# Key/value stage of a hybrid decoder layer: x arrives with the model dimension on the partitions, through a casting GpSimd DMA, and its squares come from x times itself on TensorE

## The chip, the cores and the metric

The kernel runs on the eight cores of one Trainium2 chip. Cores 0 to 3 work on the first batch element, cores 4 to 7 on the second. Each core owns 16 of the 64 blocks of 128 tokens of its element, and needs the keys and values of all 8192 tokens, which it computes for itself. The metric is the time of the slowest core in device microseconds, as the median of several runs. Engines are called by their short names: PE (TensorE), DVE (VectorE), ACT (ScalarE), POOL (GpSimd), SP (SyncE, which here only issues DMAs).

## The reference, cut to what matters

```python
h = rms_norm(x, g_in)
proj = h @ w_in
c_q, c_kv, k_pe, z_a, cb, cc, cx, z_c = split(proj)        # 256, 128, 64, 5 x 512 columns
kv = (rms_norm(c_kv, g_ckv) @ w_ukv).reshape(B, S, 4, 256)
k_nope, v = kv[..., :128], kv[..., 128:]
k = concatenate([k_nope, k_pe for every head])              # 192 wide
k = rms_norm(k, g_k)                                        # then rotary on the last 64
```

Here rms_norm(x, g) is x / sqrt(mean(x*x) + 1e-6) * g over the last axis. x is (2, 8192, 1024) in f32. Attention, the gated convolution, the output projection and the embedding gate follow, and the change does not touch them.

## The kernel before, in words

All instructions are written out by a scheduler (lines 44 to 181) that keeps one list for each engine in program order and derives the semaphore waits from the tiles that a step reads and writes. An engine works strictly down its list. So what stands ahead of a step in the program on the same engine also holds that step up. A PSUM bank also counts its readers as users, and banks are named by number (bk[0] to bk[7]).

The stages of a core, in order:

1. Setup (lines 397 to 504). SP issues three tiles of x, then 16 small constants, then weights. DVE builds the sine and cosine tables of the keys (rope_tables, line 439): one chain of steps for the sine and one for the cosine, each with buffers u and ni of its own, each ended by a Sin on ACT (line 463). Then DVE scales the 192 key/value columns of w_in by g_in (line 494), rounds w_ukv to w_uk and w_uv (lines 498 and 499), and PE transposes w_ukv's key part (line 501), from which Aabs comes.
2. The key/value stage (lines 543 to 689). 16 groups of 512 tokens, each in three parts: a front, a back a and a back b. Round r issues the front of group r, the back a of group r - 1 and the back b of group r - 2 in lockstep: run_pipelined (line 226) takes one step of each generator in turn, and starts back a one pass after the front and back b one pass after back a.
   - Front (lines 568 to 593), for each of four tiles of 128 tokens: ACT squares x with a running sum (ssqx), DVE casts x to bf16 (xb), PE transposes the eight chunks, DVE evicts them to xTg. A tile of x is loaded three tiles ahead by SP (line 565, 512 KB), into one of three buffers xt.
   - Back a (lines 595 to 631): 32 matmuls with w_kv (192 columns, banks 2 and 3), ACT's Ln and Exp for 1/rms of x, four scaled evictions to cst on ACT, DVE's squares of cst (scr) and two reductions (ssqc, ssqp), Ln and Exp (rstdc), two DVE products (vtmp, Vp), four transposes of Vp on PE, ACT's copy to KcT, and one weight job.
   - Back b (lines 633 to 674): the rotary part of the key on POOL (krg, ra, rb, krd); four matmuls of KcT with w_uk (512 columns, banks 4 and 5 in turn), each squared by ACT into sqk; DVE's reduction of sqk (ssqkn, 2048 elements for each token row) and an addition; Ln and Exp (rstdk); four transposes of krd, ACT's copy to KrT, and one weight job.
   - A weight job (lines 532 to 541) scales a half of 128 rows of w_in on DVE (1504 columns, for even jobs in two instructions) and has SP load the half after the next into the same buffer. There are 18 jobs in two buffers (wst, wst_b); the first two loads are issued ahead of the stage.
3. A barrier over all engines (line 691), after which the stage's memory is given to other tiles.
4. Four times the work on four own blocks (from line 739): load and transpose x, for the first also the tables of the queries (line 770, by the same rope_tables), query projections, convolution, attention, output.

The order of one pass through the generators is what the prediction follows. The loop that sets it:

```python
    for r in range(NG_KV + 2):
        gens = []
        if r < NG_KV:
            gens.append(kv_front(r))
        if 0 <= r - 1 < NG_KV:
            gens.append(kv_back_a(r - 1))
        if 0 <= r - 2 < NG_KV:
            gens.append(kv_back_b(r - 2))
        run_pipelined(gens, skew=0, maxlive=3)
```

Of the kernel before, what the change touches and what calls it, by code (L numbers as in the profile page):

```python
# [6 lines left out]
F32 = mybir.dt.float32  # L7
# [8 lines left out]
EPS = 1e-6  # L16
# [232 lines left out]
def build_program(debug=False, limit=None, ng_kv=16, n_m=4):  # L249
# [7 lines left out]
    din("x_kv", [8192, 1024])  # L257
    din("x_own", [16, 128, 1024])
# [13 lines left out]
    din("w_uq", [256, 768])  # L272
    din("g_ckv", [128])
    din("w_ukv", [128, 1024])
# [13 lines left out]
    def bkb(i):  # L288
        return bk[i].h[:].bitcast(BF16)
# [22 lines left out]
    gqk_pp = A("gqk_pp", [128, 1], F32)  # L312
    g_ckv_b = A("g_ckv_b", [128, 128], F32)
    g_kr_b = A("g_kr_b", [128, 64], F32)
# [20 lines left out]
    sl_x = [S.slot("x%d" % i) for i in range(4)]  # L335
    for t_ in range(NXT):
        S.dma(lambda e, t_=t_: e.dma_start(out=xt[t_][:], in_=D["x_kv"][t_ * 128:(t_ + 1) * 128, :]), sl_x[t_],
              (), [xt[t_]])
    sl_w = S.slot("wst")
# [51 lines left out]
    def rstd_from(ssq_ap, out_ap, n, reads, writes, bias_t=None):  # L391
# [47 lines left out]
    def rope_tables(pos_i, ntile, cos_t, sin_t):  # L439
# [56 lines left out]
    S.dma(lambda e: e.dma_start(out=wst[:, 0:1024], in_=D["w_ukv"]), sl_w, (), [wst])  # L496
    wukv = wst[:, 0:1024].rearrange("p (h n) -> p h n", h=4)
    cp("dve", w_uk[:], wukv[:, :, 0:128], [wst], [w_uk])
    cp("dve", w_uv[:], wukv[:, :, 128:256], [wst], [w_uv])
    for h in range(4):  # L500
        S.op("pe", lambda e, h=h: e.transpose(out=bk[1].h[:, h * 128:(h + 1) * 128], in_=wukv[:, h, 0:128],
                                             identity=idf[:]), [wst, idf], [bk[1]], sig=(h == 3))
    ts("dve", Aabs[:].rearrange("p h n -> p (h n)"), bk[1].h[:, :], gqk_pp[:], None, ALU.mult, None,
# [38 lines left out]

    xb = [A("xb0", [128, 1024], BF16), A("xb1", [128, 1024], BF16)]
    sqj1 = A("sqj", [128, 1024], BF16)
    sqjs = [sqj1, sqj1]
    xTg = [A("xTg0", [128, 8, 512], BF16), A("xTg1", [128, 8, 512], BF16)]
    ssqx = [A("ssqx0", [128, 4], F32), A("ssqx1", [128, 4], F32)]
    rstdx = [A("rstdx0", [128, 4], F32), A("rstdx1", [128, 4], F32)]
    csts = [A("cst0", [128, 4, 192], F32), A("cst1", [128, 4, 192], F32)]
    scr = A("scr", [128, 768], F32)  # L550
    sqk = A("sqk", [128, 4, 512], BF16)
    ssqc = A("ssqc", [128, 4], F32)
    ssqps = [A("ssqp0", [128, 4], F32), A("ssqp1", [128, 4], F32)]
    rstdc = A("rstdc", [128, 4], F32)
    vtmp = A("vtmp", [128, 4, 128], F32)
    ssqkn = A("ssqkn", [128, 4, 4], F32)
# [4 lines left out]
    NG_KV = ng_kv  # L561
    NT = 4 * NG_KV

    def ld_x(t):
        S.dma(lambda e: e.dma_start(out=xt[t % NXT][:], in_=D["x_kv"][t * 128:(t + 1) * 128, :]), sl_x[t % NXT],
              (), [xt[t % NXT]])

    def f_sc(t):
        G, tq, tp = t // 4, t % 4, t % 2
        gp = G % 2  # L570
        sqj = sqjs[tp]
        xt_ = xt[t % NXT]
        act(sqj[:], xt_[:], AF.Square, [xt_], [sqj, ssqx[gp]], accum=ssqx[gp][:, tq:tq + 1])
        cp("dve", xb[tp][:], xt_[:], [xt_], [xb[tp]])
        if t + NXT < NT:
            ld_x(t + NXT)

    def f_te(t):
        G, tq, tp = t // 4, t % 4, t % 2
        gp = G % 2  # L580
        ptr = bkb(tp).rearrange("p (c t) -> p c t", c=8)
        for c in range(8):
            tr(ptr[:, c, :], xb[tp][:, c * 128:(c + 1) * 128], idb[:], [xb[tp], idb], [bk[tp]], sig=(c == 7))
        cp("dve", xTg[gp][:, :, tq * 128:(tq + 1) * 128], ptr, [bk[tp]], [xTg[gp]])

    def kv_front(G):
        for tq in range(4):
            t = 4 * G + tq
            if t + 1 < NT:
                f_sc(t + 1)  # L590
            yield
            f_te(t)
            yield

    def kv_back_a(G):
        gp = G % 2
        cst = csts[gp]
        ssqp = ssqps[gp]
        for tq in range(4):
            pcv = bk[2 + tq // 2].h[:, (tq % 2) * 192:(tq % 2) * 192 + 192]  # L600
            for c in range(8):
                mm(pcv, xTg[gp][:, c, tq * 128:(tq + 1) * 128], w_kv[:, c, :], c == 0, c == 7,
                   [xTg[gp], w_kv], [bk[2 + tq // 2]], sig=(c == 7))
            if tq % 2:
# [3 lines left out]
        for tq in range(4):
            pcv = bk[2 + tq // 2].h[:, (tq % 2) * 192:(tq % 2) * 192 + 192]
            act(cst[:, tq, :], pcv, AF.Copy, [bk[2 + tq // 2], rstdx[gp]], [cst], scale=rstdx[gp][:, tq:tq + 1])  # L610
            if tq % 2:
# [522 lines left out]
def _host_inputs(x, p, positions, g_in, w_in, g_cq, w_uq, g_ckv, w_ukv, g_q, g_k, conv_w, g_oa, g_oc, w_o, w_pl,  # L1134
# [16 lines left out]
        conv_wT=f(f(conv_w)[0].reshape(3, 4, 128).transpose(2, 1, 0)),  # L1151
        w_in=f(w_in)[0], w_uq=f(w_uq)[0], g_ckv=f(g_ckv)[0], w_ukv=f(w_ukv)[0], g_q=f(g_q)[0], g_k=f(g_k)[0],
        w_o=f(w_o)[0], w_pl=f(w_pl)[0], w_plg=f(w_plg)[0],
    )
    in_maps, blocks_all = [], []
    for core in range(8):
# [10 lines left out]
        def mk(r, target):  # L1167
# [25 lines left out]
```

How the kernel before makes its waits and increments, by code:

```python
            def run(eng, lst):  # L154
                for waits, fn, inc in lst:
                    for s, v in waits:
                        eng.wait_ge(s, v)
                    if fn is not None:
                        ins = fn(eng)
                        if inc is not None:
                            ins.then_inc(inc[0], inc[1])
```

## Time and profile before

| | |
|---|---|
| Median of three runs | 1700.28 us (1697.98 to 1702.66) |
| The profiled execution: its span on the slowest core | 1698.3 us (the eight cores: 1692.3 to 1698.3) |
| The profiled execution: time around the span | not given by the page |
| Busy in the span: PE, DVE, ACT, POOL | 1101.1, 952.5, 964.3, 89.8 us |
| Key/value stage: first and last of the 16 reductions ssqkn start at | 100.3 and 333.8 us |
| First load of the stage after it is issued at | 338.2 us |

The page is of one execution on the slowest core. A line names a line of the kernel and the engine, then the tile that is written and the tiles that are read, with the buffers' numbers left out; several helpers issue the instructions, so most lines carry the number of a helper (349 for ACT's activations, 352 for DVE's and POOL's products, 379 for reductions, 382 for matmuls, 389 for transposes) and the tiles tell them apart. The chain of work that ended last is followed back from the last instruction, at each step to what released it. Idle time of an engine that is not on that chain costs nothing.

### The profile page before, as it was taken

The page shows a single profiled execution, that of the slowest core. Times are in us where ns is not written, and L with a number is a line of the kernel's source. Part 1 is how long each engine was busy: PE and PEld are TensorE (multiplying, and loading weights), DVE is VectorE, ACT ScalarE, POOL GpSimd, SP SyncE. Part 2 cuts the span into 40 slices and gives each one's busy share as a digit, 9 for nine tenths or more (in the row PEclk, how much of TensorE's full clock was granted, in tenths as well). Part 3 has the DMA queues.
Part 4 walks back from the last instruction along what each step waited for, and adds up shares of the span by engine and source line. Part 5 has one row for each costly group of instructions (what it writes and reads, how often), then busy time and mean ns, then how long its engine had stood idle before and what let it go on. Part 6 is the DMA issues. An engine that isn't in the chain of part 4 may idle for free.

```text
span 1698.3 us, 22578 instructions; the slowest of 8 cores (1692.3 to 1698.3 us)
## 1 busy us (share of the span) xinstructions
PE 1101.1 (65%) x5973; PEld 572.1 (34%) x6060; DVE 952.5 (56%) x1560; ACT 964.3 (57%) x1668; POOL 89.8 (5%) x144
## 2 busy tenths in 40 slices
PE   0254556454786743898674478887764488988775
PEld 0243445322443321444332242333332243333332
DVE  5476777546662326477332557777223657777632
ACT  0465577542583434388444437887444258988644
POOL 1023233300000000000000000000000000000000
PEclk9967677665887866899796789998886589999888
DMA  2556554010241110000012000000111000000011
GB/s 68 159 188 222 185 180 141 17 48 0 77 147 57 43 62 1 1 1 1 32 57 74 1 1 1 1 1 25 35 41 62 1 1 1 1 1 1 32 41 40
DMA packets 27148, 87.05 MB, mean 51 GB/s; under 512 B 4464, under 2 KB 7792, under 8 KB 27024
## 3 DMA queue, kind: packets, MB, share of 16 engines
q1 hardware_dynamic: 27024, 85.61, 15.1%
q8 instruction: 51, 0.84, 0.2%
q14 instruction: 73, 0.60, 0.1%
HBM read 77.21 MB, written 8.39 MB: 50 GB/s over the span
## 4 chain that ended last, share of the span: by engine, by line
DVE 31%; PE 27%; ACT 19%; issue 14%; DMA 6%; DVEq 1%; ACTq 1%; SPq 1%; POOL 0%; POOLq 0%
PE bk L382 24%; DVE racc L352 15%; ACT pt L349 5%; DMA xt<-x_kv 3%; PE bk L389 3%; ACT gt L349 2%; DMA xo<-x_own 2%; ACT e L349 2%; DVEq L157 1%; DVE ssqkn L379 1%; ACT sjk L349 1%; ACT x1b L349 1%; DVE sq L352 1%; ACT sj L349 1%; ACT sqj L349 1%
## 5 line engine op out<-in xcount | busy, mean ns | idle before, releaser
L349 ACT ACTIVATE pt<-bk,zerob,rstdk 128x512 bf16<-128x512 f32 (+3 forms) x640 | 432.5, 716 | 67.5 <-PE bk L382 22.9
L352 DVE TENSOR_TENSOR racc<-racc,pt 128x512 f32<-128x512 f32 (+3 forms) x624 | 380.6, 610 | 114.2 <-DVE racc L352 59.0
L382 PE MATMUL bk<-pt,Vp 128*128 128x512 bf16 (+3 forms) x629 | 221.5, 352 | 56.6 <-ACT pt L349 46.3
L382 PE MATMUL bk<-QrT,KrT 128*128 128x512 bf16 (+3 forms) x634 | 230.4, 363 | 1.7 <-issue 0.8
L382 PE MATMUL bk<-QpT,KcT 128*128 128x512 bf16 (+3 forms) x621 | 224.5, 362 | 4.9 <-ACT rbc L349 3.7
L382 PEld LDWEIGHTS bk<-pt,Vp 128*128 128x128 bf16 x640 | 62.4, 97 | 232.4 <-issue 224.6
L382 PE MATMUL bk<-xTh,w_own 128*128 128x260 bf16 (+1 forms) x768 | 122.1, 324 | 5.8 <-ACT ccs L367 4.2
L382 PEld LDWEIGHTS bk<-xTh,w_own 128*128 128x128 bf16 x768 | 78.6, 103 | 48.9 <-issue 9.0
L382 PE MATMUL bk<-w_o,idb 128*128 128x512 bf16 x244 | 87.7, 519 | 2.0 <-issue 1.8
L349 ACT ACTIVATE sqj<-xt 128x1024 bf16<-128x1024 f32 x64 | 67.3, 1052 | 34.4 <-DMA xt<-x_kv 30.9
L382 PEld LDWEIGHTS bk<-QrT,KrT 128*128 128x128 bf16 x640 | 63.7, 100 | 65.6 <-issue 9.8
L349 ACT ACTIVATE gt<-bk,zerob 128x512 f32<-128x512 f32 x32 | 22.0, 687 | 97.4 <-PE bk L382 89.3
L382 PEld LDWEIGHTS bk<-QpT,KcT 128*128 128x128 bf16 x640 | 64.8, 101 | 22.7 <-issue 17.5
L352 DVE TENSOR_TENSOR gt<-bk,gt 128x512 f32<-128x512 f32 x32 | 22.1, 692 | 89.1 <-ACT gt L349 89.1
L382 PE MATMUL bk<-w_kv,xTg 128*128 128x192 bf16 x512 | 68.8, 317 | 0.0
L368 DVE CAST xb<-xt 128x1024 bf16<-128x1024 f32 x64 | 45.7, 715 | 37.5 <-DMA xt<-x_kv 37.4
L382 PE MATMUL bk<-w_own,xTh 128*128 128x256 bf16 (+1 forms) x252 | 57.7, 399 | 13.0 <-DVE sza L352 7.3
L382 PE MATMUL bk<-w_plg,x1T 128*128 128x512 bf16 x248 | 64.3, 398 | 0.6 <-issue 0.2
L382 PEld LDWEIGHTS bk<-w_kv,xTg 128*128 128x128 bf16 x512 | 63.3, 130 | 3.5
L389 PE MATMUL bk<-idb,xob 128*128 128x128 bf16 x128 | 16.2, 307 | 73.6 <-DVE xob L356 73.6
L352 DVE TENSOR_TENSOR x<-bk,xr 128x512 f32<-128x512 f32 x32 | 22.1, 692 | 69.4 <-PE bk L382 69.4
L389 PE MATMUL bk<-idb,xb 128*128 128x128 bf16 x512 | 46.9, 246 | 21.6 <-DVE xb L368 20.9
(189 smaller groups left out, 1662.5 us busy)
## 6 DMA issues: line engine op xcount, KB each, us to landing
xt<-x_kv SPq DMA_DIRECT2D x64, 512.0 KB, 4.8
xo<-x_own SPq DMA_DIRECT2D x16, 512.0 KB, 4.3
xr<-x_own SPq DMA_DIRECT2D x16, 512.0 KB, 4.2
out_own<-outst SPq DMA_DIRECT2D x16, 512.0 KB, 3.0
wst<-w_in SPq DMA_DIRECT2D x8, 752.0 KB, 6.3
wst_b<-w_in SPq DMA_DIRECT2D x8, 752.0 KB, 5.4
wst<-w_o SPq DMA_DIRECT2D x8, 512.0 KB, 4.1
wst<-w_plg SPq DMA_DIRECT2D x8, 512.0 KB, 4.0
```

Source lines behind the costliest of these rows:

```text
L157: eng.wait_ge(s, v)
L349: return S.op("act", lambda e: e.activation(**kw), reads, writes, sig)
L352: return S.op(eng, lambda e: e.tensor_tensor(out=out_, in0=in0, in1=in1, op=op), reads, writes)
L368: return S.op(eng, lambda e: e.tensor_copy(out=out_, in_=in_), reads, writes)
L379: return S.op(eng, lambda e: e.tensor_reduce(out=out_, in_=in_, axis=AX.X, op=ALU.add), reads, writes)
L382: return S.op("pe", lambda e: e.matmul(out_, lhsT=lhsT, rhs=rhs, start=start, stop=stop), reads, writes, sig)
L389: return S.op("pe", lambda e: e.transpose(out=out_, in_=in_, identity=ident), reads, writes, sig)
```

## The change

- x comes as x_kvT [16, 128, 8, 512]: group, row within a chunk of the model dimension, chunk, token. POOL loads a whole group (2 MB in f32) with one DMA that casts to bf16, into one of three buffers xg. The first three loads are the first instructions of POOL; the load of group G + 3 is issued at the end of the front of group G.
- The front of a group has only matmuls and two copies left. For each tile of 128 tokens, 16 matmuls: eight of the x chunk with w_kv (192 columns, tiles 0 and 1 in bank 0, tiles 2 and 3 in bank 1), and between them eight of the same chunk with itself (128 columns, into bank 2 or 3), whose diagonal holds the sums of squares. After tiles 1 and 3 ACT copies 384 columns, unscaled, to cst, which has three buffers now.
- Back a no longer has matmuls with w_kv. DVE multiplies the bank with the identity (scg) and reduces it to ssqx, squares cst, reduces as before, and three small steps bring the norms of x and of c_kv into one tile st8, so that one Ln and one Exp serve both. The values take one product (Vp) and no longer g_ckv: that gain is multiplied into w_ukv in the setup (wukg). The square sums of k_pe are scaled by two small DVE steps at the end.
- Back b has one more product on POOL (krg times 1/rms of x), and reads sq8 in the place of ssqp.
- rope_tables releases u and ni after each of the two tables, so that the second table uses the memory of the first.
- SP no longer loads x for this stage. The constant g_ckv is loaded as one column.

```diff
-    NXT = 3
-    xt = [A("xt%d" % i, [128, 1024], F32) for i in range(NXT)]
+    NXG = 3
+    xg = [A("xg%d" % i, [128, 8, 512], BF16) for i in range(NXG)]
...
+    def ld_x(g):
+        S.dma(lambda e: e.dma_start(out=xg[g % NXG][:], in_=D["x_kvT"][g]), sl_x[g % NXG], (), [xg[g % NXG]], e="pool")
+
+    for g_ in range(NXG):
+        ld_x(g_)
...
         for tab, off, eng in ((sin_t, 0.0, "dve"), (cos_t, 0.25, "dve")):
+            mk2 = AR.mark()
...
             act(tab[:].rearrange("p a b -> p (a b)"), u[:], AF.Sin, [u, zerob], [tab], scale=SIN_SCALE, bias=zerob[:])
+            AR.release(mk2)
...
+    wukg = A("wukg", [128, 4, 256], F32)
+    ts("dve", wukg[:].rearrange("p h n -> p (h n)"), wst[:, 0:1024], g_ckv_pp[:], None, ALU.mult, None,
+       [wst, g_ckv_pp], [wukg])
+    cp("dve", w_uk[:], wukg[:, :, 0:128], [wukg], [w_uk])
...
     def kv_front(G):
+        x_ = xg[G % NXG]
+        bg = bk[2 + G % 2]
+        cst = csts[G % 3]
         for tq in range(4):
-            t = 4 * G + tq
-            if t + 1 < NT:
-                f_sc(t + 1)
-            yield
-            f_te(t)
-            yield
+            bp = bk[tq // 2]
+            pcv = bp.h[:, (tq % 2) * 192:(tq % 2) * 192 + 192]
+            pg = bg.h[:, tq * 128:(tq + 1) * 128]
+            for c in range(8):
+                xc = x_[:, c, tq * 128:(tq + 1) * 128]
+                mm(pcv, xc, w_kv[:, c, :], c == 0, c == 7, [x_, w_kv], [bp], sig=(c == 7))
+                mm(pg, xc, xc, c == 0, c == 7, [x_], [bg], sig=(c == 7))
+            if tq % 2:
+                cp("act", cst[:, tq - 1:tq + 1, :].rearrange("p a b -> p (a b)"), bp.h[:, 0:384], [bp], [cst])
+            yield
+            yield
+        if G + NXG < NG_KV:
+            ld_x(G + NXG)
 
     def kv_back_a(G):
...
+        cst, sq8, st8 = csts[G % 3], ssqcs[G % 2], st8s[G % 2]
+        bg = bk[2 + G % 2]
+        tt("dve", scg[:].rearrange("p (a b) -> p a b", a=4), bg.h[:, :].rearrange("p (a b) -> p a b", a=4),
+           bc(idf[:], 1, 4), ALU.mult, [bg, idf], [scg])
+        red(ssqx[:], scg[:].rearrange("p (a b) -> p a b", a=4), [scg], [ssqx])
         cstf = cst[:].rearrange("p a b -> p (a b)")
         tt("dve", scr[:], cstf, cstf, ALU.mult, [cst], [scr])
         yield
         scr3 = scr[:].rearrange("p (a b) -> p a b", a=4)
-        red(ssqc[:], scr3[:, :, 0:128], [scr], [ssqc])
-        red(ssqp[:], scr3[:, :, 128:192], [scr], [ssqp])
+        red(sq8[:, 0:4], scr3[:, :, 0:128], [scr], [sq8])
+        red(sq8[:, 4:8], scr3[:, :, 128:192], [scr], [sq8])
+        ts("dve", st8[:, 0:4], ssqx[:], 1.0 / 1024, EPS, ALU.mult, ALU.add, [ssqx], [st8])
+        ts("dve", ssqx[:], sq8[:, 0:4], 1.0 / 128, None, ALU.mult, None, [sq8], [ssqx])
+        stt("dve", st8[:, 4:8], st8[:, 0:4], EPS, ssqx[:], ALU.mult, ALU.add, [st8, ssqx], [st8])
         yield
-        rstd_from(ssqc[:], rstdc[:], 128, [ssqc], [rstdc])
+        act(st8[:], st8[:], AF.Ln, [st8, zerob], [st8], bias=zerob[:])
+        act(st8[:], st8[:], AF.Exp, [st8, zerob], [st8], scale=-0.5, bias=zerob[:])
         yield
-        tt("dve", vtmp[:], cst[:, :, 0:128], bc(rstdc[:], 2, 128), ALU.mult, [cst, rstdc], [vtmp])
-        yield
-        tt("dve", Vp[:, 4 * G:4 * G + 4, :], vtmp[:], bc(g_ckv_b[:], 1, 4), ALU.mult, [vtmp, g_ckv_b], [Vp])
+        tt("dve", Vp[:, 4 * G:4 * G + 4, :], cst[:, :, 0:128], bc(st8[:, 4:8], 2, 128), ALU.mult, [cst, st8], [Vp])
         yield
...
         cp("act", KcT[:, G * 512:(G + 1) * 512].rearrange("p (a b) -> p a b", a=4), ptv[:, 0:4, :], [bk[6]], [KcT])
+        tt("dve", sq8[:, 4:8], sq8[:, 4:8], st8[:, 0:4], ALU.mult, [sq8, st8], [sq8])
+        tt("dve", sq8[:, 4:8], sq8[:, 4:8], st8[:, 0:4], ALU.mult, [sq8, st8], [sq8])
         job_consume()
...
         tt("pool", krg[:], cst[:, :, 128:192], bc(g_kr_b[:], 1, 4), ALU.mult, [cst, g_kr_b], [krg])
+        tt("pool", krg[:], krg[:], bc(st8[:, 0:4], 2, 64), ALU.mult, [krg, st8], [krg])
...
-            x_kv=x[b],
+            x_kvT=xkvT[b],
```

## Rows read from the trace of the kernel before

**Rows 1.** The page's first line and its busy times.
```profile
span 1698.3 us, 22578 instructions; the slowest of 8 cores (1692.3 to 1698.3 us)
...
PE 1101.1 (65%) x5973; PEld 572.1 (34%) x6060; DVE 952.5 (56%) x1560; ACT 964.3 (57%) x1668; POOL 89.8 (5%) x144
```
**Rows 2.** Chain that ended last, 0 to 440 us: start us, us, what.
```profile
100.26 2.28 DVE ssqkn L379
...
106.23 6.93 DMA xt<-x_kv
...
240.67 2.27 DVE ssqkn L379
...
326.87 2.29 DVE ssqkn L379
333.79 2.30 DVE ssqkn L379
```
**Rows 3.** Timeline of late rounds: start us, us, engine, line, operation, tiles, shapes, count.
```profile
271.21 0.59 PE L389 MATMUL bk<-idb,Vp 128*128 128x128 bf16 x4 [2.53 <-DVE Vp L352]
...
272.02 1.06 PE L389 MATMUL bk<-idb,xb 128*128 128x128 bf16 x8
...
272.87 3.81 PE L382 MATMUL bk<-w_kv,xTg 128*128 128x192 bf16 x32
...
315.60 2.27 DVE L379 TENSOR_REDUCE ssqkn<-sqk 128x16 f32<-128x2048 bf16 x1
```
**Rows 4.** Groups by shape, 60 to 338 us: busy us, mean ns | idle before.
```profile
L349 ACT ACTIVATE sqk<-bk 128x512 bf16<-128x512 f32 x64 | 37.5, 586 | 1.9 <-PE bk L382 0.2
L379 DVE TENSOR_REDUCE ssqkn<-sqk 128x16 f32<-128x2048 bf16 x16 | 36.4, 2277 | 4.4 <-ACT sqk L349 4.4
...
L382 PE MATMUL bk<-w_uk,KcT 128*128 128x512 bf16 x49 | 21.5, 442 | 55.8 <-ACT sqk L349 55.2 <-ACT KcT L367 0.4
...
L352 DVE TENSOR_TENSOR scr<-cst 128x768 f32<-128x768 f32 x16 | 17.0, 1065 | 8.9 <-ACT cst L349 8.8
...
L352 DVE TENSOR_TENSOR Vp<-vtmp,g_ckv_b 128x512 bf16<-128x512 f32 x16 | 11.5, 720 | 1.7 <-DVE vtmp L352 0.2
...
L379 DVE TENSOR_REDUCE ssqc<-scr 128x4 f32<-128x512 f32 x16 | 10.8, 673 | 0.1
...
L356 DVE TENSOR_SCALAR w_own<-wst_b,g_in_pp 128x1504 bf16<-128x1504 f32 x8 | 8.3, 1041 | 0.0
...
L379 DVE TENSOR_REDUCE ssqp<-scr 128x4 f32<-128x256 f32 x16 | 6.5, 406 | 0.0
...
L349 ACT ACTIVATE rstdc<-ssqc,epsb 128x4 f32<-128x4 f32 x16 | 4.8, 297 | 22.3 <-DVE ssqc L379 22.3
...
L352 DVE TENSOR_TENSOR ssqkn<-ssqkn,ssqp 128x16 f32<-128x16 f32 x16 | 4.5, 280 | 0.7
```
**Rows 5.** Timeline of the setup.
```profile
1.07 1.34 SPq L337 DMA_DIRECT2D xt<-x_kv  x3
...
17.76 2.29 DVE L352 TENSOR_TENSOR ang<-posf,invf 128x2048 f32<-128x2048 f32 x1
...
31.80 1.22 DVE L358 TENSOR_SCALAR u<-ang 128x2048 f32<-128x2048 f32 x1
...
33.32 2.00 ACT L349 ACTIVATE sinK<-u,zerob 128x2048 f32<-128x2048 f32 x1
...
59.15 1.09 PE L501 MATMUL bk<-idf,wst 128*128 128x128 f32 x4 [9.63 <-DMA wst<-w_ukv]
```
**Rows 6.** Window of 20 us: busy by engine, PE clock, DMA share, GB/s.
```profile
180.00:200.00 20.00, 10.87 (x100) 8.81 (x99) 14.99 (x21) 13.04 (x31) 5.30 (x8) 0.74 0.64 237
```
**Rows 7.** Timeline of the query tables.
```profile
360.15 0.42 DVE L358 TENSOR_SCALAR u<-ang 128x512 f32<-128x512 f32 x1
...
361.60 0.72 ACT L349 ACTIVATE sinQ<-u,zerob 128x512 f32<-128x512 f32 x1
```
**Rows 8.** DMA issues, 60 to 340 us: KB each, median us to landing.
```profile
xt<-x_kv SPq DMA_DIRECT2D x61, 512.0 KB, 4.6
```

More of the change, by code:

```diff
@@ L272, in build_program @@
     din("w_uq", [256, 768])
-    din("g_ckv", [128])
+    din("g_ckv", [128, 1])
     din("w_ukv", [128, 1024])
@@ L312, in build_program @@
     gqk_pp = A("gqk_pp", [128, 1], F32)
-    g_ckv_b = A("g_ckv_b", [128, 128], F32)
+    g_ckv_pp = A("g_ckv_pp", [128, 1], F32)
     g_kr_b = A("g_kr_b", [128, 64], F32)
@@ L329, in build_program @@
     m_regionB = AR.mark()
-    NXT = 3
-    xt = [A("xt%d" % i, [128, 1024], F32) for i in range(NXT)]
+    NXG = 3
+    xg = [A("xg%d" % i, [128, 8, 512], BF16) for i in range(NXG)]
     sl_const = S.slot("const")
     sl_const2 = S.slot("const2")
[L335 to L338, printed above, removed]
+    sl_x = [S.slot("x%d" % i) for i in range(NXG)]
+    def ld_x(g):
+        S.dma(lambda e: e.dma_start(out=xg[g % NXG][:], in_=D["x_kvT"][g]), sl_x[g % NXG], (), [xg[g % NXG]], e="pool")
+    for g_ in range(NXG):
+        ld_x(g_)
     sl_w = S.slot("wst")
@@ L416, in build_program @@
         (lambda e: e.dma_start(out=gk_pp[:], in_=D["g_k"][0:128].rearrange("(p o) -> p o", o=1)), [gk_pp]),
-        (lambda e: e.dma_start(out=g_ckv_b[:], in_=D["g_ckv"].partition_broadcast(128)), [g_ckv_b]),
+        (lambda e: e.dma_start(out=g_ckv_pp[:], in_=D["g_ckv"]), [g_ckv_pp]),
         (lambda e: e.dma_start(out=g_kr_b[:], in_=D["g_k"][128:192].partition_broadcast(128)), [g_kr_b]),
@@ L496, in build_program @@
     S.dma(lambda e: e.dma_start(out=wst[:, 0:1024], in_=D["w_ukv"]), sl_w, (), [wst])
-    wukv = wst[:, 0:1024].rearrange("p (h n) -> p h n", h=4)
-    cp("dve", w_uk[:], wukv[:, :, 0:128], [wst], [w_uk])
-    cp("dve", w_uv[:], wukv[:, :, 128:256], [wst], [w_uv])
+    wukg = A("wukg", [128, 4, 256], F32)
+    ts("dve", wukg[:].rearrange("p h n -> p (h n)"), wst[:, 0:1024], g_ckv_pp[:], None, ALU.mult, None,
+       [wst, g_ckv_pp], [wukg])
+    cp("dve", w_uk[:], wukg[:, :, 0:128], [wukg], [w_uk])
+    cp("dve", w_uv[:], wukg[:, :, 128:256], [wukg], [w_uv])
     for h in range(4):
-        S.op("pe", lambda e, h=h: e.transpose(out=bk[1].h[:, h * 128:(h + 1) * 128], in_=wukv[:, h, 0:128],
-                                             identity=idf[:]), [wst, idf], [bk[1]], sig=(h == 3))
+        S.op("pe", lambda e, h=h: e.transpose(out=bk[1].h[:, h * 128:(h + 1) * 128], in_=wukg[:, h, 0:128],
+                                             identity=idf[:]), [wukg, idf], [bk[1]], sig=(h == 3))
     ts("dve", Aabs[:].rearrange("p h n -> p (h n)"), bk[1].h[:, :], gqk_pp[:], None, ALU.mult, None,
@@ L541, in job_consume @@
         job_issue()
[L543 to L549, printed above, removed]
+    csts = [A("cst%d" % i, [128, 4, 192], F32) for i in range(3)]
     scr = A("scr", [128, 768], F32)
+    scg = A("scg", [128, 512], F32)
     sqk = A("sqk", [128, 4, 512], BF16)
[L552 to L555, printed above, removed]
+    ssqx = A("ssqx", [128, 4], F32)
+    ssqcs = [A("ssqc0", [128, 8], F32), A("ssqc1", [128, 8], F32)]
+    st8s = [A("st80", [128, 8], F32), A("st81", [128, 8], F32)]
     ssqkn = A("ssqkn", [128, 4, 4], F32)
@@ L561, in build_program @@
     NG_KV = ng_kv
[L562 to L576, printed above, removed]
@@ L591, in kv_front @@
             yield
-            f_te(t)
             yield
+        if G + NXG < NG_KV:
+            ld_x(G + NXG)
     def kv_back_a(G):
[L596 to L604, printed above, removed]
-                yield
@@ L606, in kv_back_a @@
-        rstd_from(ssqx[gp][:], rstdx[gp][:], 1024, [ssqx[gp]], [rstdx[gp]])
-        yield
[L608 to L611, printed above, removed]
-                yield
+        cst, sq8, st8 = csts[G % 3], ssqcs[G % 2], st8s[G % 2]
+        bg = bk[2 + G % 2]
+        tt("dve", scg[:].rearrange("p (a b) -> p a b", a=4), bg.h[:, :].rearrange("p (a b) -> p a b", a=4),
+           bc(idf[:], 1, 4), ALU.mult, [bg, idf], [scg])
@@ L659, in kv_back_b @@
         yield
-        tt("dve", ssqkn[:], ssqkn[:], bc(ssqp[:], 2, 4), ALU.add, [ssqkn, ssqp], [ssqkn])
+        tt("dve", ssqkn[:], ssqkn[:], bc(sq8[:, 4:8], 2, 4), ALU.add, [ssqkn, sq8], [ssqkn])
         yield
@@ L1151, in _host_inputs @@
         conv_wT=f(f(conv_w)[0].reshape(3, 4, 128).transpose(2, 1, 0)),
-        w_in=f(w_in)[0], w_uq=f(w_uq)[0], g_ckv=f(g_ckv)[0], w_ukv=f(w_ukv)[0], g_q=f(g_q)[0], g_k=f(g_k)[0],
+        w_in=f(w_in)[0], w_uq=f(w_uq)[0], g_ckv=f(f(g_ckv)[0].reshape(128, 1)), w_ukv=f(w_ukv)[0], g_q=f(g_q)[0], g_k=f(g_k)[0],
         w_o=f(w_o)[0], w_pl=f(w_pl)[0], w_plg=f(w_plg)[0],
     )
+    xkvT = [f(x[b].reshape(16, 512, 8, 128).transpose(0, 3, 2, 1)) for b in range(2)]
     in_maps, blocks_all = [], []
```

15 lines of the change are left out of this document (2 added, 13 removed).

## The prediction

> **What bounds the kernel now.** I read the page's first lines, then the chain of work that ended last in order of time, then the groups of instructions in the key/value stage, then timelines of single rounds and of the setup. The profiled execution spans 1698.3 us [rows 1]; the page gives no other time for it, and the median of the three runs lies 2.0 us above. The sum below is made in microseconds of this span and laid on the median.
>
> The change touches only what lies ahead of the stage barrier and one small table after it. In the key/value stage each group of 512 tokens ends on one DVE reduction, the sum of squares of the keys ("ssqkn"). Sixteen of them mark the rounds. The chain shows the first at 100.26 us, the last at 333.79 [rows 2]: 233.5 us for fifteen intervals. The reader is to see two regimes in it. The first eight intervals, to 240.67, take 140.4 us, 17.6 each: here the w_in weights are loaded too, and the chain has one wait for x in each round, seven of them of 5.0 to 7.4 us. The two weight loads of a round stand on SP's queue ahead of the x tiles, and only three tiles of x have a buffer. In the next five intervals, to 315.60 [rows 3], no such wait stands in the chain, and a round takes 15.0 us. So the loads bound the early rounds, a chain across DVE, ACT and PE the later ones. ACT's squares of x, DVE's cast and DVE's eviction of the transposes are large in busy time, yet mostly stand in idle time of their engines.
>
> **The change, part by part.** *Removed:* 64 squares of x on ACT, 64 casts and 64 evictions on DVE, 512 transposes. *Added on PE:* 512 matmuls of 128 columns with x against itself. A transposing matmul took 1.06/8 = 0.13 us, a 192-column one 3.81/32 = 0.12 [rows 3], so PE work stays as it is: one tile is now one block of 8 x 0.12 + 8 x 0.13 = 2.0 us, four blocks 8.0 us for a group. *Added on DVE, per group:* the product with the identity (as Vp, 0.72) and its reduction (as ssqc, 0.67) and five small steps; one of the two 512-column products (0.72) goes.
>
> *The new round.* Steps are issued in a fixed interleaving, and every engine works in order. I therefore follow one round from DVE's first step until DVE is free for the same step again, with the means of [rows 4]:
> - DVE: product 0.72, reduction 0.67, squares of cst 1.07, reductions 0.67 and 0.41, three small steps at 0.28 (as the small addition): 4.38.
> - ACT Ln and Exp 0.60; DVE Vp 0.72: 5.70.
> - PE: transposes of Vp 0.59 [rows 3], the second key matmul 0.44, then the block of the group's last tile, 2.0, which the program puts in front of the later key matmuls: 8.73.
> - ACT, in its order: the copy of that block (384 columns; 512 take 0.59, I take 0.50), the copy to KcT and the second square at 0.59 each: 10.40. The copy to KcT now stands behind the last tile's copy, so it waits for PE's whole block. This is the new wait. Behind it queue the three later squares, and for those wait PE's fourth key matmul and DVE's reduction.
> - Fourth key matmul 0.44, fourth square 0.59, reduction 2.28, addition 0.28: 13.99.
> Handovers, near 0.1 us each where one step waits for another, less the overlap of neighbours on one engine, add some 0.6, an estimate: **14.6 us**. In eight rounds a weight job stands between that addition and the next round on DVE, 1.04 for 1504 columns and up to two instructions: 1.2. The other job of a round falls in DVE's idle time ahead of the long reduction; without that cover it would cost as much again. The bounds are 13.5 (blocks of 1.5 us, contention of the squares gone) and 16.0 (every handover in full, blocks of 2.3 us).
>
> Thirteen intervals have a front beside them: 13 x 14.6 + 8 x 1.2 = 199.4. The next has none (without block and copy about 12.0), and the last stays as it is, 333.79 - 326.87 = 6.9 [rows 2]. Together 218.3 against 233.5: **-15.2**.
>
> *The start.* Both sine tables now share one buffer, so the second, begun at 31.80, waits for ACT's sine, which ends at 35.3 [rows 5]: +3.5. The weights are scaled once more ahead of their transposes (1024 columns, 0.7 by the 1504-column row, and a handover): +0.9. The constants: DVE's first table step, which waits for them, starts at 17.76. SP no longer issues x ahead of them, -1.3 [rows 5], but 6.3 MB of x now run beside them; at 237 GB/s, the fullest 20 us of the early rounds [rows 6], these last 26.6 us, from 2 to 28.6, so the other end is +11. Nearest is today's own row, small loads beside 1.6 MB of x; I take +1. The weights' transposes, done at 60.2 now, are then done at 65.6, and the first block follows at once: the x of three groups is there. First group's end 73.6, second's 82.3 (transposes among it), then 11.9 from DVE's first step to the start of the reduction: 94.2 against 100.26, **-6**.
>
> *After the barrier,* the query tables share their buffer too: the second, begun at 360.15, waits until 362.3 [rows 7], and the sines and gates stand behind it: **+2.2**.
>
> *Costed at nothing:* removed squares, casts and evictions, beyond the wait for x that they fed. Cover of the new loads: x is asked for about two rounds before its group starts. If that cover is gone, the stage runs at the stream's pace (third rival). On POOL the load waits for the group's last block and holds back the rotary work queued behind it, for which PE's transposes of the rotary keys wait; it is 89.8/16 = 5.6 us a round [rows 1] and one product more, and has 14.6 us.
>
> Sum: -15.2 - 6 + 2.2 = -19.0, so **1681**.
>
> **The rivals.** *Constants late* (start at the far end, +10 on my value): 1691. For it: two queues feed the same engines; against: the constants are small. The Trainium skill, "DMA: Bandwidth & Descriptors", section "Queues, rings and completion order", says that an engine serves its queues in turn, a packet at a time; by that rule the constants would neither stay ahead of x nor wait for all of it, and no run here yet shows it.
>
> *It does not relieve what it means to relieve.* If the weight jobs, or POOL's issue of a load, become the late thing, the early rounds stay at 17.6: 8 x (17.6 - 15.8) = 14 us more, 1695. For it: the weights keep SP's depth of two buffers, and POOL's price of an issue is in no row: SP's three took 1.34 [rows 5], and above 14.6 - 6.6 = 8 us each POOL would set the round. Against: it is x that the chain waits for today, never a weight, and a weight buffer has a whole round to fill.
>
> *Slower: x's stream sets the rounds.* All of x, 33.6 MB, now comes through one queue with a cast, and no row shows a casting load. With T us for a load of 2.1 MB the last group lands at 2 + 16T, and its last reduction starts some 24 us later (its blocks 8, 9 to the reduction of a round without a front, 6.9 for the last). With the +2.2 this is even with today at T = 19.1, that is 110 GB/s. Below T = 18 the stream is hidden. Bounds from rows: the plain stage moved 237 GB/s (T = 8.9); a plain tile lands in 4.6 us at the median [rows 8], four in a row T = 18.4; half of 237 GB/s, with the weights' 13 MB sharing the engines (3.5 us a group), T = 21.2, which gives +33: 1733. I take the hidden side: the plain stream of the same bytes, kept up over 20 us, is the nearest row. The skill's same page, section "Measured", has a load issued from GpSimd at 341 GB/s for 1 MB (one core, no word of a cast); by it an estimate of T is near 6 and the sum stays; no run here shows it.
>
> **How the numbers follow.** Forecast 0.57 (own range 1667 to 1694, from rounds of 13.5 to 15.6); constants late 0.12; no relief 0.12; stream bound 0.19. The range 1662 to 1715 reaches past the no-relief case and leaves out most of the slow rival and a little below. A difference under 0.3% (5 us) can't be told from none here: faster 0.66, same 0.13, slower 0.21.
>
> **What would show it.** Right: intervals between the sixteen reductions near 15.8, then 14.6; no wait for x in the chain; in each round ACT's copy to KcT directly behind the last tile's copy; the second sine table starting at the end of the first sine; first reduction near 94, last near 313. Wrong: PE idle until x in every round; POOL busy in issuing; the first table step after 25 us; late rounds under 13.5 or over 16 us.

## The result, and the profile after

The kernel after the change takes **1694.03 us** in the median (1691.84 at the lowest), against 1700.28. The ratio is 0.996, with a 95% interval of 0.9944 to 0.9977: 4 to 9.5 us faster, 6.3 by the medians. The forecast was 1681, a gain of 19. The sign was right, the size three times too large. Two of the five executions after (1721 and 1727 us) ran with one half of the chip at a lower granted clock and are left out.

The page of the profiled execution after, its span and busy times, which answer to [rows 1]:

```profile
span 1692.5 us, 22016 instructions; the slowest of 8 cores (1684.9 to 1692.5 us)
...
PE 1103.1 (65%) x6060; PEld 567.6 (34%) x6060; DVE 896.6 (53%) x1529; ACT 877.9 (52%) x1476; POOL 90.1 (5%) x176
```

DVE lost 56 us of work and ACT 86, and the span lost 5.8. PE and POOL stay where they were. Most of the removed work stood in idle time.

The chain of work that ended last, 0 to 440 us (start us, us, what), which answers to [rows 2]:

```profile
20.29 8.81 DMA g_qr_b<-g_q
...
29.68 2.30 DVE ang L355
...
102.47 2.30 DVE ssqkn L382
...
231.55 2.30 DVE ssqkn L382
...
305.41 2.30 DVE ssqkn L382
...
317.87 2.30 DVE ssqkn L382
324.81 2.30 DVE ssqkn L382
```

The chain holds no wait for x between the first and the last ssqkn, where before had seven. Step by step against the forecast:

| | forecast | measured |
|---|---|---|
| DVE's first table step (ang) starts at | 18.8 | 29.68 |
| first ssqkn | 94.2 | 102.47 |
| eight early intervals, each | 15.8 | (231.55 - 102.47)/8 = 16.14 |
| five late intervals, each | 14.6 | (305.41 - 231.55)/5 = 14.77 |
| interval without a front, last interval | 12.0, 6.9 | 12.46, 6.94 |
| all fifteen, against 233.5 before | 218.3 | 222.3 |
| last ssqkn, against 333.79 before | 312.5 | 324.81 |

So the rounds gave 11.2 us and the start took 2.2 of it back, where it was to give 6. From the last ssqkn to the end of the span it is 3.2 us more than before, 2.2 of them forecast. Together -5.8.

The timeline of the setup and of the query tables (start us, us, engine, line, operation, tiles, count), which answers to [rows 5, 7]:

```profile
1.55 1.78 POOL L338 DMA_DIRECT2D xg<-x_kvT  x3 [0.85 <-POOLq L250]
...
7.51 7.05 SPq L420 DMA_DIRECT2D g_ckv_pp<-g_ckv  x1
14.61 5.64 SPq L421 DMA_DIRECT2D g_kr_b<-g_k  x1
...
29.68 2.29 DVE L355 TENSOR_TENSOR ang<-posf,invf 128x2048 f32<-128x2048 f32 x1
...
45.24 2.00 ACT L352 ACTIVATE sinK<-u,zerob 128x2048 f32<-128x2048 f32 x1
47.35 1.23 DVE L361 TENSOR_SCALAR u<-ang 128x2048 f32<-128x2048 f32 x1 [3.54 <-ACT sinK L352]
...
354.81 0.43 DVE L361 TENSOR_SCALAR u<-ang 128x512 f32<-128x512 f32 x1 [2.20 <-ACT sinQ L352]
```

POOL issues 6.3 MB of x in its first microseconds, and SP's issues of the constants beside it come to a stand: 7.05 us for one, 5.64 for the next. The last constant, g_qr_b, is issued at 20.29 and lands 8.8 us later, and on it DVE's first step waits. That it waits for this one is the program's doing: the fourteen constants ahead of the masks share one semaphore, and each reader waits for its full count. The table step itself reads only posk_i and invf, which by the rows below had landed near 14 and 5 us. The constants lie the same way in the kernel before, where g_qr_b landed at 17.2 us. The second sine table waits for the first sine, 3.54 us, and the query's 2.20, both as forecast.

The DMA issues of the first 75 us (KB each, median us to landing; the loads of x are listed at their written size):

```profile
xg<-x_kvT POOLq DMA_DIRECT2D x3, 1024.0 KB, 18.4
...
idf<-ident SPq DMA_DIRECT2D x1, 64.0 KB, 1.9
posk_i<-pos_kv SPq DMA_DIRECT2D x1, 32.0 KB, 11.9
...
invf<-inv_freq SPq DMA_DIRECT2D x1, 16.0 KB, 3.5
...
g_in_pp<-g_in_pp SPq DMA_DIRECT2D x1, 4.0 KB, 22.6
```

A window of that stretch and two of a late round (busy by engine, granted PE clock, DMA share, GB/s; the bytes counted are the written ones):

```profile
10.00:20.00 10.00, 0.00 (x0) 0.00 (x0) 0.00 (x0) 0.00 (x0) 0.00 (x0) 1.00 1.00 150
...
245.20:247.40 2.20, 2.20 (x36) 2.20 (x34) 1.20 (x1) 0.81 (x2) 1.82 (x4) 1.00 0.80 138
255.50:257.80 2.30, 2.30 (x17) 1.92 (x15) 0.00 (x0) 0.00 (x0) 0.00 (x0) 0.50 0.00 0
```

From 10 to 20 us the DMA engines are busy all the time, and no compute engine does anything.

The timeline of a late round:

```profile
254.72 0.58 PE L392 MATMUL bk<-idb,Vp 128*128 128x128 bf16 x4 [5.80 <-DVE ssqc L355]
...
257.56 0.31 PE L385 MATMUL bk<-xg 128*128 128x128 bf16 x1
257.85 0.48 ACT L370 COPY cst<-bk 128x384 f32<-128x384 f32 x1 [3.58 <-PE bk L385]
258.23 0.59 ACT L370 COPY KcT<-bk 128x512 bf16<-128x512 bf16 x1
258.41 0.60 POOL L338 DMA_DIRECT2D xg<-x_kvT  x1 [8.50 <-ACT cst L370]
...
258.96 1.09 PE L385 MATMUL bk<-w_uk,KcT 128*128 128x512 bf16 x2 [1.09 <-ACT KcT L370]
```

ACT's copy to KcT stands directly behind the last tile's copy, and that copy waits for PE's whole block: the new wait of the forecast. Behind it stands one that the forecast doesn't have. PE is idle for 1.09 us until the copy to KcT is done and only then takes the third and the fourth key matmul. These belong to the group before the one that is copied and read other columns, but the scheduler counts KcT as one tile. POOL pays 0.60 us to issue a group's load.

The groups by shape, 60 to 338 us (busy us, mean ns | idle before):

```profile
L382 DVE TENSOR_REDUCE ssqkn<-sqk 128x16 f32<-128x2048 bf16 x16 | 36.6, 2286 | 80.8 <-ACT sqk L352 80.8
```

DVE now idles 80.8 us ahead of its long reductions, against 4.4 in [rows 4]. The work that filled that time is gone, but a late round takes hardly less (14.8 us against 15.0), since the chain through it has stayed.

### The profile page after: what moved, and what is told of

It is laid out like the page before. It is cut to its first block, busy times and chain, and to the rows that moved or that the text cites. A ratio compares the mean times of both kernels' runs of the same rounds, so it can differ in the third digit from the quotient of the medians.

```text
span 1692.5 us, 22016 instructions; the slowest of 8 cores (1684.9 to 1692.5 us)
## 1 busy us (share of the span) xinstructions
PE 1103.1 (65%) x6060; PEld 567.6 (34%) x6060; DVE 896.6 (53%) x1529; ACT 877.9 (52%) x1476; POOL 90.1 (5%) x176
## 4 chain that ended last, share of the span: by engine, by line
DVE 34%; PE 28%; ACT 19%; issue 12%; DMA 3%; DVEq 2%; SPq 1%; ACTq 1%; POOL 0%; POOLq 0%
PE bk L385 25%; DVE racc L355 15%; ACT pt L352 4%; ACT gt L352 3%; PE bk L392 3%; DVE ssqkn L382 2%; ACT e L352 2%; DMA xo<-x_own 2%; DVEq L157 2%; ACT sjk L352 1%; ACT x1b L352 1%; ACT sqk L352 1%; DVE sq L355 1%; ACT sj L352 1%; DVE scr L355 1%
## 5 line engine op out<-in xcount | busy, mean ns | idle before, releaser
L385 PE MATMUL bk<-pt,Vp 128*128 128x512 bf16 (+3 forms) x640 | 224.9, 351 | 59.8 <-ACT pt L352 48.6
L385 PE MATMUL bk<-QpT,KcT 128*128 128x512 bf16 (+3 forms) x640 | 231.0, 361 | 3.7 <-ACT rbc L352 3.7
L385 PE MATMUL bk<-w_kv,xg 128*128 128x192 bf16 x512 | 104.1, 299 | 0.0
L385 PE MATMUL bk<-xg 128*128 128x128 bf16 x512 | 102.0, 260 | 0.0
L382 DVE TENSOR_REDUCE ssqkn<-sqk 128x16 f32<-128x2048 bf16 x16 | 36.6, 2286 | 80.8 <-ACT sqk L352 80.8
L385 PEld LDWEIGHTS bk<-QpT,KcT 128*128 128x128 bf16 x640 | 64.5, 101 | 20.9 <-issue 15.7
L392 PE MATMUL bk<-idb,xob 128*128 128x128 bf16 x128 | 16.2, 307 | 75.0 <-DVE xob L359 75.0
L392 PE MATMUL bk<-idb,Vp 128*128 128x128 bf16 x64 | 8.6, 280 | 85.5 <-DVE ssqc L355 60.2
L385 PEld LDWEIGHTS bk<-xg 128*128 128x128 bf16 x512 | 62.0, 121 | 5.1 <-issue 3.0
L385 PEld LDWEIGHTS bk<-w_kv,xg 128*128 128x128 bf16 x512 | 62.2, 121 | 2.0
```

Source lines behind the costliest of these rows:

```text
L382: return S.op(eng, lambda e: e.tensor_reduce(out=out_, in_=in_, axis=AX.X, op=ALU.add), reads, writes)
L385: return S.op("pe", lambda e: e.matmul(out_, lhsT=lhsT, rhs=rhs, start=start, stop=stop), reads, writes, sig)
L392: return S.op("pe", lambda e: e.transpose(out=out_, in_=in_, identity=ident), reads, writes, sig)
```

## The experiments

The kernel before was measured again beside each of the four groups of experiments; its median was 1700.8, 1700.3, 1700.7 and 1701.9 us. Ratios are to it. All edits but one are made to the kernel after. That kernel was measured only once, so a gain against its 1694.03 carries also the 1.6 us by which the kernel before moved between groups.

**1. Constants ahead of x.**

```diff
-    for g_ in range(NXG):
-        ld_x(g_)
...
     cp("pool", idb[:], idf[:], [idf], [idb])
+    for g_ in range(NXG):
+        ld_x(g_)
```

> The changed kernel with its first three loads of x issued on POOL only after the constants have landed (behind the cast of the identity). Theory 'constants queue behind x': DVE's first table step, at 29.7 us in the changed kernel, moves to 15 to 18 us, all sixteen reductions move earlier by the same 12 to 14 us, the rounds keep their lengths (16.1 early, 14.8 late), and the time is 1680 to 1684 beside 1700 of before. Rival 'SP's own issue is slow' (the 4-byte columns, or the order of the constants): the first table step stays near 29 us and the time near 1694.

Measured: 1680.74 us, ratio 0.9883 (0.9863 to 0.9903). The chain of this kernel, 0 to 440 us:

```profile
7.17 5.74 DMA g_qr_b<-g_q
...
13.49 2.30 DVE ang L353
...
86.78 2.30 DVE ssqkn L380
...
309.39 2.30 DVE ssqkn L380
```

The first table step comes 16.2 us earlier, the first ssqkn 15.7, the last 15.4; the early intervals stay at (215.98 - 86.78)/8 = 16.15. The same 4 KB load lands as follows (DMA issues, 0 to 75 us):

```profile
g_in_pp<-g_in_pp SPq DMA_DIRECT2D x1, 4.0 KB, 2.1
```

2.1 us where it took 22.6, and every issue of a constant on SP takes 0.4 to 0.5 us. One moved loop is worth 13.3 us by the medians.

**2. One group ahead of the constants, two behind them.** As experiment 1, with the first of the three loads left in its old place.

```diff
-    for g_ in range(NXG):
+    for g_ in range(1):
         ld_x(g_)
...
     cp("pool", idb[:], idf[:], [idf], [idb])
+    for g_ in range(1, NXG):
+        ld_x(g_)
```

> The changed kernel with only one of its three first loads of x ahead of the constants, the other two behind them. Theory 'constants queue behind x': a dose. One load keeps the engines busy for about 9 us, so DVE's first table step lies between the 13.5 us without x ahead and the 29.7 us with three: 17 to 21. Rival 'any x on the other queue is enough to spoil SP's issue': 26 or more.

Measured, a single execution: 1683.36 us. The first table step starts at 16.87, the first ssqkn at 90.63. With none, one and three groups ahead it starts at 13.5, 16.9 and 29.7. The delay grows with the amount of x, so it isn't the mere presence of a second queue. What no run tries is the other way round: x ahead, but posk_i and invf on a semaphore of their own and the table steps first in DVE's list (a product of two constants that landed near 27 us stands ahead of them now).

**3. Second sine table in memory of its own.**

```diff
-            mk2 = AR.mark()
-            u = A("u", [128, n], F32)
-            ni = A("ni", [128, n], I32)
+            if tab is cos_t and ntile == 64:
+                u = T(KcT.h[:].bitcast(F32)[:, 0:n], KcT.b)
+            else:
+                u = A("u", [128, n], F32)
+            if tab is sin_t:
+                ni = A("ni", [128, n], I32)
...
-            AR.release(mk2)
```

> The changed kernel with a buffer of its own for each table's u again (the cosine table of the keys computes in memory of KcT that is not in use yet). Theory 'the second table waits for the sine on ACT': DVE's idle 3.5 us ahead of the second table of the keys and 2.2 us ahead of that of the queries are gone; first reduction 3.5 us earlier; time 5 to 6 us under the changed kernel, 1688 to 1689. Rival 'these waits are hidden by something behind them': under 2 us.

Measured: 1689.28 us, ratio 0.9935 (0.9915 to 0.9955); 4.8 us less than after, where the two waits are 3.54 + 2.20 = 5.7. The cost of the shared buffers is a little under what was forecast.

**4. ACT's copy of the last tile one step later, behind the copy to KcT.**

```diff
+            yield
             if tq % 2:
                 cp("act", cst[:, tq - 1:tq + 1, :].rearrange("p a b -> p (a b)"), bp.h[:, 0:384], [bp], [cst])
             yield
-            yield
```

> The changed kernel with ACT's copy of a tile pair to cst issued one step later, so that the copy to KcT and the second square of the keys no longer stand behind the copy that waits for the last block. Theory 'new wait on ACT, in front of KcT': fourth square and reduction come about 1.0 us earlier in each of 13 rounds: rounds 15.1 early and 13.7 late, time 12 to 14 us under the changed kernel, 1680 to 1682. Rival 'PE's order alone sets it' (the later key matmuls stand behind the last block on PE, whatever ACT does): rounds within 0.3 us of 16.1 and 14.8, time within 4 us of 1694.

Measured: 1679.26 us, ratio 0.9878 (0.9858 to 0.9898). The timeline of a late round:

```profile
245.98 0.58 ACT L370 COPY KcT<-bk 128x512 bf16<-128x512 bf16 x1 [1.38 <-PE bk L385]
246.46 0.60 ACT L352 ACTIVATE sqk<-bk 128x512 bf16<-128x512 f32 x1
247.81 0.84 PE L385 MATMUL bk<-w_uk,KcT 128*128 128x512 bf16 x2
248.00 0.48 ACT L370 COPY cst<-bk 128x384 f32<-128x384 f32 x1 [0.94 <-PE bk L385]
```

The order of the two copies has turned round, and the copy to KcT runs beside PE's block. Early intervals take (222.40 - 102.56)/8 = 14.98, late ones (290.82 - 222.40)/5 = 13.68: 1.1 less each. That is as expected; the time, 14.8 us under the kernel after, is a little better. The wait of the copy to KcT for the block is shown to lie on the chain.

**5. The last tile's block three steps later.**

```diff
         for tq in range(4):
+            if tq == 3:
+                for _ in range(3):
+                    yield
```

> The changed kernel with the front's last block of 16 matmuls issued three steps later, behind the third key matmul on PE and with its copy behind the squares on ACT. Theory 'a chain across engines bounds the round, and the last block lies in it': the chain loses most of the block (2.0), the copy (0.5) and part of the fourth square's delay: rounds 2 to 3 us shorter, 13 to 14 early and 12 to 12.7 late, time 26 to 36 us under the changed kernel, 1658 to 1668. Rival 'PE's work or the DMA engines bound the round': rounds shrink by less than 1 us, time above 1682.

Measured: 1692.56 us, ratio 0.9951 (0.9933 to 0.9969). A miss: hardly better than after. By the number alone the rival would have won; the timeline of a late round shows why it hasn't:

```profile
256.69 0.58 PE L385 MATMUL bk<-w_uk,KcT 128*128 128x512 bf16 x1 [0.82 <-ACT KcT L370]
...
259.20 0.63 PE L385 MATMUL bk<-w_uk,KcT 128*128 128x512 bf16 x1
259.39 0.48 ACT L370 COPY cst<-bk 128x384 f32<-128x384 f32 x1 [1.37 <-PE bk L385]
...
259.99 0.60 ACT L352 ACTIVATE sqk<-bk 128x512 bf16<-128x512 f32 x1
```

The block has left its place in front of the third key matmul and stands between the third and the fourth. The last square now waits for the fourth matmul and for the copy of that block. The edit moved the wait by one key matmul and didn't take it off the chain.

**6. The same block five steps later, behind all key matmuls.** The edit of experiment 5 with 5 in the place of 3.

> The changed kernel with the last block five steps later: behind the fourth key matmul on PE, its copy behind the fourth square on ACT. Theory 'a chain across engines bounds the round': block and copy now lie beside DVE's long reduction; late rounds 11.7 to 12.7 (PE's own work is near 11.5), early ones 13.3 to 14.3 (the DMA engines' share of x, 6.8 us a group, and of the weights, 6.5), time 27 to 36 us under the changed kernel, 1658 to 1667. Rival 'PE is the bound as soon as it is asked': late rounds above 13.5, time above 1675.

Measured: 1665.87 us, ratio 0.9797 (0.9768 to 0.9825). The timeline of a late round:

```profile
253.51 1.08 PE L385 MATMUL bk<-w_uk,KcT 128*128 128x512 bf16 x2 [0.82 <-ACT KcT L370]
...
255.63 2.29 DVE L382 TENSOR_REDUCE ssqkn<-sqk 128x16 f32<-128x2048 bf16 x1 [3.05 <-ACT sqk L352]
256.71 0.48 ACT L370 COPY cst<-bk 128x384 f32<-128x384 f32 x1 [1.18 <-PE bk L385]
```

The block and its copy now run beside the long reduction. Early intervals take (216.68 - 101.69)/8 = 14.37, late ones (280.81 - 216.68)/5 = 12.83, 1.8 and 1.9 less than after, both a little above what was expected. All the work of DVE and ACT is still there, so this and experiment 4 show that the place of the block and its copy is worth 1.9 of the late rounds' 14.8 us. The rest of the chain, of which DVE's own steps are the largest part, stays.

**7. The mends of 1, 3 and 6 together.**

> Three mends in one: first loads of x behind the constants, a buffer of its own for each table, last block behind the key matmuls. Theory: the parts add, since they act in stretches that follow each other: -13 for the constants, -5 for the tables, -27 to -36 for the block, 1640 to 1650. Rival 'the earlier start is lost in later waits for x or weights' (x now starts 13 us later): above 1656.

Measured: 1650.75 us, ratio 0.9698 (0.967 to 0.9726). The parts alone gave 13.3 + 4.8 + 28.2 = 46.3, together they give 43.3, which lies just outside the expected 1640 to 1650.

**8. More x on the stream.** After each load of a group inside the rounds, three quarters of it once more into a tile that nobody reads.

```diff
         if G + NXG < NG_KV:
             ld_x(G + NXG)
+            S.dma(lambda e: e.dma_start(out=xdup[:], in_=D["x_kvT"][G + NXG][:, 0:6, :]), sl_dup, (), [xdup], e="pool")
```

> The changed kernel with 1.75 times the x traffic in the rounds: behind each load of a group POOL issues a second one of six of its eight chunks into a tile that nobody reads. Theory 'x's stream is hidden by a margin': the engines need about 11.9 us a round for x instead of 6.8. Late rounds stay at 14.8; early ones, with 6.5 us of weights, become bound by the engines and go from 16.1 to 17.5 to 19. Theory 'the stream already sets the rounds': late rounds grow with it too, to over 18.

Measured, a single execution: 1693.72 us, early intervals (231.30 - 100.16)/8 = 16.4, late ones 14.75. The queues and issues of 100 to 232 us, first of this kernel (packets, MB, share of the 16 engines), then of the kernel after:

```profile
q0 software_dynamic: 2535, 16.05, 71.2%
q1 hardware_dynamic: 2192, 10.90, 27.1%
...
wst<-w_in SPq DMA_DIRECT2D x6, 752.0 KB, 14.5
```

```profile
q0 software_dynamic: 1239, 8.97, 45.4%
q1 hardware_dynamic: 2160, 10.80, 26.6%
...
wst<-w_in SPq DMA_DIRECT2D x6, 752.0 KB, 6.4
```

The DMA engines are full (71.2 + 27.1 = 98.3% of the stretch), the weights land in 14.5 us in the place of 6.4, and they stand in the chain now, but an early round grows by only 0.25 us in the mean. The late ones say little here, since the last load of x is issued at 258 us. The part of the expectation that foresaw early rounds of 17.5 us or more missed: 71.2% of 132 us is 94 us for 16.05 MB written, that is 15.3 groups of 1.05 MB, or 6.1 us of all engines for a group, less than was assumed. In the kernel after it is 45.4% of 132 us for 8.6 groups, or 7.0 us. With 7 us in a round of 16, x's stream doesn't bound this kernel.

**9. Both weight jobs of a round in DVE's idle time.**

```diff
     def kv_back_a(G):
...
         job_consume()
+        job_consume()
...
     def kv_back_b(G):
...
-        job_consume()
```

> The changed kernel with both weight jobs of a round in DVE's idle time behind Vp, none between the small addition and the next round. Theory 'the second job lies on the chain': the early rounds lose it, 16.1 to 14.9, late ones stay at 14.8, time 8 to 10 us under the changed kernel, 1684 to 1686. Rival 'the early rounds are longer because x and the weights share the DMA engines': early rounds stay above 15.7, time above 1690.

Measured: 1689.47 us, ratio 0.9941 (0.9916 to 0.9966). Early intervals are (229.66 - 112.39)/8 = 14.66, as long as late ones: the job's 1.4 us are gone from the round. But the chain has a new wait at the start:

```profile
92.95 18.36 DMA wst_b<-w_in
...
112.39 2.29 DVE ssqkn L382
```

The back a of the second group asks for two weights that were loaded only one round before, beside the x prefetch. The time is 3.5 us above the upper end of what was expected: of the 12.7 us that the fifteen intervals gain, the way from the first table step to the first ssqkn loses 8.1.

**10. The mends of experiments 7 and 9 together.**

> The kernel with the three mends, and both weight jobs in DVE's idle time behind Vp. Theory 'the second job lies on the chain': early rounds from 14.5 to 13.2, time 8 to 10 us under the kernel with three mends, 1640 to 1643. Rival 'the DMA engines are full in the early rounds now' (x 6 us and weights 4.5 us a round): early rounds stay above 14, time above 1647.

Measured: 1641.88 us, ratio 0.9645 (0.961 to 0.968). Rounds take 12.7 us, less than the 13.2 expected, and the weight wait is there too, in the chain:

```profile
73.31 15.98 DMA wst_b<-w_in
...
90.38 2.29 DVE ssqkn L380
```

**11. The same, without weight jobs in the second group.**

```diff
-        job_consume()
-        job_consume()
+        if G != 1:
+            job_consume()
+            job_consume()
```

> As all four mends together, but the second group's back a takes no weight job, so that the two loads issued in the first group's back a have one round more to land. Theory (the wait of 16 us for a weight in the second group is only that load being asked for too late beside the x prefetch, and no other thing stands close behind it): the wait leaves the chain, the first long reduction starts at 81 to 84 us in the place of 90.4, the rounds stay at 12.7 us, and the time is 1632 to 1637. Rival (the weight stream is short of the bandwidth x leaves over, so the wait only moves to the third group): first reduction early, but a weight wait later in the chain, and a time of 1639 to 1643, as without this edit.

Measured: 1638.36 us, ratio 0.9639 (0.9605 to 0.9674). No wait for these weights stands in the chain of the stage any more; the first ssqkn starts at 80.6, the last at 266.94. The wait was only a load asked for too late, and it moved nowhere else. The time lies between what the two sides expected: over the eight cores of the profiled execution the median of the last ssqkn came 5.0 us earlier than in experiment 10, that of the spans became 3.0 shorter. The two intervals overlap, so that 11 beats 10 isn't shown; that both beat the kernel before and the kernel after is.

**12. The kernel before, with small weight loads.**

```diff
-        S.dma(lambda e: e.dma_start(out=w_[:, 0:ncols], in_=src_ap), sl_ws[k % 2], (), [w_])
+        S.dma(lambda e: e.dma_start(out=w_[:, 0:64], in_=src_ap[:, 0:64]), sl_ws[k % 2], (), [w_])
...
+    for w_ in wsts:
+        S.op("pool", lambda e, w_=w_: e.memset(w_[:], 0.01), (), [w_])
     job_issue()
     job_issue()
```

> The kernel before, where each weight load brings only its first 64 columns (the weights used later are therefore not the reference's; all instructions stay). Theory 'in the early rounds x waits behind the weight loads on SP's queue': without their bytes the waits for x are gone, early rounds fall from 17.6 to 15.3 to 16.2 (the later rounds' 15.0 and DVE's job), time 1700 to 1680 to 1690. Rival 'three tiles of buffer alone make x late': early rounds stay above 17, time above 1696.

Measured: 1682.75 us, ratio 0.9897 (0.985 to 0.9943). Early intervals fall from 17.6 to (224.40 - 100.36)/8 = 15.5, and late ones stay at 15.0. One wait for x is left in the chain between the rounds' reductions, where seven were:

```profile
184.05 4.18 DMA xt<-x_kv
```

So x was late in the early rounds of the kernel before because of the weights' bytes. Whether these held x up by their place ahead of it on SP's queue, as read, or by their share of the DMA engines, the edit can't tell, as it takes both away.

## Why the prediction was wrong, point by point

- **The step that failed** is the term of the constants: "Nearest is today's own row, small loads beside 1.6 MB of x; I take +1." It measured 29.68 - 17.76 = +11.9, just past the other end of its own bound (+11), and "the first table step after 25 us" was one of its own signs of being wrong. The rival "constants late", at 1691 with a chance of 0.12, is what happened. The bound came close, though not by its own path: it had x fill the engines to 28.6 us; the third load landed near 26.4, and the last constant, issued late because SP's issues had stalled, at 29.1. The choice between the ends was wrong, since it went by a row with a quarter of the bytes. Experiment 1 shows it (13.3 us back), experiment 2 that it goes by the amount. What the term also left out is that the first step waits for all fourteen constants, though it reads two. The forecast's 1681 is nearly what experiment 1 measured, 1680.74, though in part by chance: there the constants came 4.3 us earlier than in before, which hides the next point.
- **The sum of the misses:** the start is 8.2 us worse than forecast, the rounds 4.0 and the rest 1.0, which takes -19.0 to -5.8. The start lost less than the constants' 10.9 because the way from the table step to the first ssqkn took 72.8 us and not 75.4.
- **Rounds, mis-sized:** -11.2 in the place of -15.2. Early rounds were 0.3 us longer than forecast, late ones 0.2, the one without a front 0.5. The term for the weight job was 1.2 and measured 16.14 - 14.77 = 1.37, which experiment 9 returns. A late round exceeds the 13.99 that the sum has ahead of its handovers by 0.78, and some 0.6 of that lie behind the copy to KcT: from its start to the long reduction the sum has 0.59 + 0.59 + 0.44 + 0.59 = 2.2 us, and the last five rounds with a front took 2.65 to 3.13, 2.8 in the mean. The sum lets only the fourth key matmul wait there; in the trace the third does so too, and both wait for the copy to KcT, a wait by the name of the tile and not by the columns. No run takes it away, so what it costs stays open.
- **Right:** x is no longer waited for in any round (experiment 12 shows that the wait came from the weights' bytes). The round is bound by the chain the forecast wrote out, but for the wait just named, with the new wait of the copy to KcT behind PE's block (experiments 4 and 6). The shared buffers cost waits of 3.54 and 2.20 (experiment 3). The last interval is 6.94.
- **Stream bound**, the slower rival, is refuted: experiment 8 puts 1.75 times the stream in at a cost of 0.25 us in a round. T comes to 6.1 us there and to 7.0 in the kernel after, against the 19.1 at which it would have been even. The Trainium skill, "DMA: Bandwidth & Descriptors", section "Measured", has 341 GB/s for a 1 MB load issued from GpSimd, by which 2.1 MB take 6.2 us, an estimate. The traces agree within 15%.
- **No relief** isn't what happened, though its 1695 lies nearest to the measured 1694: that is chance. The early rounds fell by 1.4 us, and POOL's price of an issue is 0.60.
- On how the two queues share the engines: idf, issued ahead of x, landed in 1.9 us, the next three constants in 3.5, 11.9 and 18.4, and the eight that were issued between 2.9 and 7.5 us in 20.0 to 22.6, so near 26 to 28 us, when the last of x landed too. The Trainium skill, same page, section "Queues, rings and completion order", has an engine serve its queues in turn, a packet at a time. By that the constants should not have waited for all of x; the later ones in this trace did, nearly, and SP's issues stalled with them. What inside the DMA engines makes it so stays open here.

## What to carry to other kernels

A prefetch that isn't needed for 75 us should be issued behind the small loads that everything waits for, even from another queue: here a load of 4 KB took 22.6 us beside it and 2.1 without it. See also what a wait counts: one semaphore for fourteen loads, or one name for a tile that is written in pieces, makes a step wait for more than it reads (what that costs wasn't measured here). Where engines run through several groups in lockstep, removing work from an engine with idle time gains little; put the next group's block where the chain waits for something long anyway (here beside the 2.3 us reduction), and check in the timeline that it has passed the last step it held up, since a move that is too short gains nothing. And what is taken off a chain inside the rounds may come back as a load asked for too late at their start.

## What the runs showed of the hardware that was not expected

- SP's issue of a DMA, 0.4 to 0.5 us, took 7.05 and 5.64 us while the engines were full with another queue's loads. In experiment 1, without them, the issues of the constants stayed at 0.5 or below; with one load ahead (experiment 2) the longest took 1.43.
- PE's block of the last tile ran at a granted clock of 0.50 (its level of 1.2 GHz), 2.3 us for 16 matmuls, after PE had been idle for 5.80 us ahead of Vp's transposes; at 245.2 it ran at 1.00 (2.4 GHz) and did 36 instructions in 2.2 us. So the block that lies on the chain cost about twice what the same work did at 245.2.
- A casting load of a group takes 6.1 us (experiment 8) to 7.0 us (the kernel after) of all 16 engines, for 2.1 MB read.
